# A diffusion-transformer layer: the opening of its first feed-forward block, with the adaptive normalisation's affine step on another engine and the first loads, fillers and small jobs in another order

### What does this kernel compute?

```python
def modulate(h, shift, scale):
    return h * (1 + scale) + shift

def swiglu(h, w_gate, w_up, w_down):
    return (jax.nn.silu(h @ w_gate) * (h @ w_up)) @ w_down

def ffn_sublayer(t, shift, scale, gate, norm_g, w_gate, w_up, w_down):
    h = modulate(rms_norm(t, norm_g), shift, scale)
    return t + gate * (MACARON_WEIGHT * swiglu(h, w_gate, w_up, w_down))

# in the layer (D_MODEL 1024, D_FF 2816, DEPTH 1)
    ml = jnp.split((jax.nn.silu(c) @ ada_w[i] + ada_b[i])[:, None, :], N_MOD, axis=-1)
    mc = jnp.split((jax.nn.silu(c_ctx) @ ada_w[i] + ada_b[i])[None, None, :], N_MOD, axis=-1)
    x = ffn_sublayer(x, ml[0], ml[1], ml[2], ffn1_norm[i], ffn1_w_gate[i], ffn1_w_up[i], ffn1_w_down[i])
    ctx = ffn_sublayer(ctx, mc[0], mc[1], mc[2], ffn1_norm[i], ffn1_w_gate[i], ffn1_w_up[i], ffn1_w_down[i])
    # then the mixer (an S5 scan and chunked linear attention), a second ffn_sublayer, a final norm
```

### Which lines change?

The affine step (scale and shift) of the eight `h` tiles moves from ACT to DVE: before, ACT made `h_hi` with it, and DVE made it a second time for `h_lo`; after, DVE makes it once, ACT rounds a copy to `h_hi`, and DVE subtracts. Weight unit 1 is loaded ahead of the first quarter of `ada_w`. POOL's split of unit 2 waits until two tiles of `h_lo` are there. The matmuls of the first two tiles go tile by tile (hi, then lo) rather than hi of both, then lo of both. Five instead of three plain normalised tiles are made ahead of the first quarter. There are 25 filler matmuls instead of 10. `s5_roots` and `s5_powers` move from the third and fourth tile of the first segment to the opening, the two first `ada_add` go behind the last quarter, and `ada_row` and `cs_wide` get another place in SBUF.

```diff
--- before.py
+++ after.py
@@ -125,7 +125,7 @@
 LAST_BANKS = (4, 6, 2, 0)
 FFN2_JOBS = SEG0_JOBS + KD * (PAIRS - 1) + len(LAST_ORDER)
 HT = NL // 2
-PLAIN = 3
+PLAIN = 5
 QUARTERS = 4
 QW = D // QUARTERS
 HK = KD // 2
@@ -541,8 +541,8 @@
     ada_q = [[place(f"ada_q{b}_{g}", [P, KD, QW], F32, at=quarter_at[b][g]) for g in range(2)] for b in range(3)]
     squares = place("squares", [P, 6, D], F32, at=scratch_at)
     scaled = place("scaled", [P, KD, NT], F32, at=scratch_at)
-    ada_row = place("ada_row", [P, 2, 2 * QW], F32, at=scratch_at + 40 * KB)
-    cs_wide = place("cs_wide", [P, KD, STRIP], F32, at=scratch_at + 44 * KB)
+    ada_row = place("ada_row", [P, 2, 2 * QW], F32, at=ada_at + 4 * ADA_RING * D)
+    cs_wide = place("cs_wide", [P, KD, STRIP], F32, at=ada_at + 4 * ADA_RING * D + 4 * KB)
 
     def quarter_tile(g, q):
 
@@ -953,8 +953,8 @@
                     sp.dma_start(quarter_tile(g, q)[:, :, :], ada_cols_src[:, :, c:c + QW]).then_inc(ada_here0[g][q], 16)
 
             first_unit(0)
+            first_unit(1)
             quarter(0)
-            first_unit(1)
             first_unit(2)
             quarter(1)
             sp.wait_ge(row_made, 2)
@@ -1204,6 +1204,8 @@
                     for v in range(part.useg):
                         n = units + part.units + v
                         pool.wait_ge(w_here[n % 4], i * (4 * part.useg) + 16 * (n // 4 + 1))
+                        if fresh and n == 2:
+                            pool.wait_ge(h_ok, 2)
                         if not fresh or n >= 4:
 
                             user = js.gu(v - 4) if v >= 4 else js.jobs - KD + 2 * v + 1
@@ -1361,15 +1363,17 @@
             spread_roots()
             wait_read(pe, JOB["open"])
             wait_read(pe, JOB["ffn1"])
+            keep_busy(8)
             pe.wait_ge(cond_ok, 1)
             row_products(0, 1)
             keep_busy(3)
             turn_rows(0, (1,))
+            keep_busy(6)
             row_products(0, 0)
             keep_busy(2)
             pe.wait_ge(cond_ok, 3)
             turn_rows(0, (0,))
-            keep_busy(5)
+            keep_busy(8)
 
             def s5_side(i, v, j):
 
@@ -1551,12 +1555,8 @@
                     if joint:
                         joint_start(0)
                         joint_start(1)
-                        for k in range(2):
-                            for v in range(2):
-                                joint_hi(v, k)
-                        for k in range(2):
-                            for v in range(2):
-                                joint_lo(v, k)
+                        joint_step((0, 1), 0)
+                        joint_step((0, 1), 1)
                         row_products(1, 1)
                         row_products(1, 0)
                         joint_start(2)
@@ -2238,9 +2238,7 @@
                     act.activation(ada_row[:, q % 2, c], lat(JOB["open"])[:, c], ACT.Copy).then_inc(row_ok, 1)
                 for k in (2 * q, 2 * q + 1):
                     act.wait_ge(xn_ok, k + 1)
-                    for t, v in ((slice(0, NL), 0), (slice(NL, NT), 1)):
-                        ins = act.activation(h_hi[:, k, t], scaled[:, k, t], ACT.Identity, scale=amul[:, 0, k, v:v + 1], bias=mod[:, k, v:v + 1])
-                    ins.then_inc(h_hi_ok, 1)
+                    act.activation(h_hi[:, k, :], scaled[:, k, :], ACT.Copy).then_inc(h_hi_ok, 1)
                 if q == 1:
                     s5_trig()
 
@@ -3270,10 +3268,6 @@
                         if q == 0 and part.segs == 0:
                             for k in ((2, 3, 4), (5, 6), (7,), ())[f_]:
                                 ada_add(ADA_START, k)
-                            if f_ == 2:
-                                s5_roots()
-                            if f_ == 3:
-                                s5_powers()
                         if part.side:
                             j = js.side(2 * f_ + 1)
                             if f_ + 1 < SEG:
@@ -3445,15 +3439,15 @@
                     dve.sem_inc(slot_read[JOB["open"] % 4], 1)
                     quarter_scale(q).then_inc(cols_ok, 1)
                     dve.wait_ge(cols_ok, 1)
-                dve.sem_inc(xn_ok, 2)
+                for k in (2 * q, 2 * q + 1):
+                    for t, v in ((slice(0, NL), 0), (slice(NL, NT), 1)):
+                        last = TS(scaled[:, k, t], scaled[:, k, t], amul[:, 0, k, v:v + 1], mod[:, k, v:v + 1], ALU.mult, ALU.add)
+                    last.then_inc(xn_ok, 1)
 
             def quarter_low(q):
 
                 for k in (2 * q, 2 * q + 1):
                     dve.wait_ge(h_hi_ok, k + 1)
-                    for t, v in ((slice(0, NL), 0), (slice(NL, NT), 1)):
-                        last = TS(scaled[:, k, t], scaled[:, k, t], amul[:, 0, k, v:v + 1], mod[:, k, v:v + 1], ALU.mult, ALU.add)
-                    link(last)
                     TT(h_lo[:, k, :], scaled[:, k, :], h_hi[:, k, :].bitcast(F32), ALU.subtract).then_inc(h_ok, 1)
 
             for t in range(6):
@@ -3481,11 +3475,13 @@
             quarter_low(1)
             quarter_mod(2)
             quarter_low(2)
-            ada_add(ADA_START, 0)
+            s5_roots()
             quarter_mod(3)
             quarter_low(3)
             dve.sem_inc(s5_in_used, 1)
-            ada_add(ADA_START, 1)
+            for k in range(2):
+                ada_add(ADA_START, k)
+            s5_powers()
             ffn(JOB["ffn1"], PARTS1, NT, 0, 0)
             norm_mixer()
 
```

### Where does the old version spend its time?

One profiled execution on the slowest core, in us unless ns is written; L12 is line 12 of the kernel. 1 busy time (PEld: TensorE's weight loads), 2 busy tenths in 40 slices (PEclk: granted clock), 3 DMA queues, 4 the chain that ended last, 5 costly groups with the idle time before them and its releaser, 6 DMA issues.

```text
span 1356.3 us, 21482 instructions
## 1 busy us (share of the span) xinstructions
PE 1335.7 (98%) x8556; PEld 1232.4 (91%) x8556; DVE 861.7 (64%) x1383; ACT 395.6 (29%) x750; POOL 650.0 (48%) x408
## 2 busy tenths in 40 slices
PE   6899999999999999999999999999999999999998
PEld 5799999999999999998888888888898999999997
DVE  5687368568656556427656649836768765555666
ACT  4310010210210110124735321122132555544455
POOL 3164443543543534442732346636567455655554
PEclk9999999999999999999999999999999999999999
DMA  9553353454345245223222479484736233344322
GB/s 318 170 172 81 118 159 114 126 138 135 111 131 157 84 126 173 65 55 109 79 63 52 118 213 254 149 266 162 215 96 203 63 94 94 104 117 114 102 74 83
DMA packets 242798, 178.18 MB, mean 131 GB/s; under 512 B 33288, under 2 KB 219916, under 8 KB 242700
## 3 DMA queue, kind: packets, MB, share of 16 engines
q1 hardware_dynamic: 222640, 145.78, 37.7%
q10 hardware_dynamic: 20060, 31.04, 7.0%
HBM read 156.93 MB, written 19.86 MB: 130 GB/s over the span
## 4 chain that ended last, share of the span: by engine, by line
PE 96%; DVE 2%; ACT 1%; ACTq 1%; issue 0%; DVEq 0%
PE ps L1274 48%; PE ps L1635 14%; PE ps L2040 13%; PE ps L2099 7%; PE ps L1285 1%; PE ps L1913 1%; PE ps L1529 1%; PE ps L1480 1%; PE ps L2126 1%; PE ps L1950 1%; PE ps L1738 1%; PE ps L1317 1%; PE ps L1775 1%; PE ps L1536 0%; ACT squares L2196 0%; PE ps L1861 0%
## 5 line engine op out<-in xcount | busy, mean ns | idle before, releaser
L1177 POOL TENSOR_SCALAR w_hi<-w_raw 128x1024 fp32r<-128x1024 f32 x128 | 152.8, 1194 | 532.0 <-PE ps L1274 280.4
L1180 POOL TENSOR_TENSOR w_lo<-w_raw,w_hi 128x1024 fp32r<-128x1024 f32 x128 | 325.0, 2539 | 10.7
L1274 PE MATMUL ps<-h_hi,w_lo 128*128 128x384 f32 (+2 forms) x984 | 287.4, 351 | 0.0
L1274 PE MATMUL ps<-h_hi,w_hi 128*128 128x384 f32 (+2 forms) x984 | 283.0, 346 | 0.0
L1274 PE MATMUL ps<-h_lo,w_hi 128*128 128x384 f32 (+2 forms) x984 | 282.9, 346 | 0.0
L1274 PEld LDWEIGHTS ps<-h_hi,w_lo 128*128 128x128 f32 x984 | 175.9, 188 | 15.0 <-issue 4.3
L1274 PEld LDWEIGHTS ps<-h_lo,w_hi 128*128 128x128 f32 x984 | 177.8, 188 | 10.4
L1274 PEld LDWEIGHTS ps<-h_hi,w_hi 128*128 128x128 f32 x984 | 177.5, 188 | 10.7
L1252 POOL TENSOR_TENSOR w_lo<-w_raw,w_hi 128x512 fp32r<-128x512 f32 x90 | 115.6, 1297 | 104.7 <-ACT w_hi L2672 103.0
L2923 DVE SCALAR_TENSOR_TENSOR ada_acc<-ada_w,cs,ada_acc 128x1024 f32<-128x1024 f32 x70 | 110.7, 1615 | 8.2 <-DMA ada_w<-in_ada_w_dram 6.1
L2040 PE MATMUL ps<-h_hi,w_hi 128*128 128x256 f32 x360 | 102.0, 283 | 0.0
(11 more groups left out here) (452 smaller groups left out, 2648.9 us busy)
## 6 DMA issues: line engine op xcount, KB each, us to landing
w_raw<-in_ffn_w_gate_dram SPq DMA_DIRECT2D x44, 512.0 KB, 4.9
w_raw<-in_ffn_w_up_dram SPq DMA_DIRECT2D x44, 512.0 KB, 4.1
w_raw<-in_ffn_w_down_dram SPq DMA_DIRECT2D x44, 512.0 KB, 4.0
ada_w<-in_ada_w_dram ACTq DMA_DIRECT2D x32, 512.0 KB, 3.9
w_raw<-in_w_in_dram SPq DMA_DIRECT2D x32, 512.0 KB, 4.1
ada_w<-in_ada_w_dram SPq DMA_DIRECT2D x24, 512.0 KB, 4.0
ada_q<-in_ada_w_dram SPq DMA_DIRECT2D x8, 1024.0 KB, 11.0
c_scr<-cp ACTq DMA_DIRECT2D x16, 288.0 KB, 3.6
```

What stands on the lines that cost most here:

```text
L1177: pool.tensor_scalar(w_hi[:, s, 0:cols], w_raw[:, s, 0:cols], 1.0, 1.0, ALU.mult, ALU.mult)\
L1180: pool.tensor_tensor(w_lo[:, s, 0:cols], w_raw[:, s, 0:cols], w_hi[:, s, 0:cols].bitcast(F32), ALU.subtract).then_inc(w_split, 1)
L1274: last = pe.matmul(mv[2], st, mv[part], start=(first and q == 0), stop=(n == len(terms) - 1 and q == 2))
```

### What were the times without the change?

| what | value |
|---|---|
| time, median of 3 | 1358.0 us (1357.83 to 1359.31) |
| profiled execution: its own time | 1358.0 us |
| profiled execution: span of the trace | 1356.3 us |
| PE busy | 1335.7 us, 98% |
| PEld busy | 1232.4 us, 91% |
| DVE busy | 861.7 us, 64% |
| POOL busy | 650.0 us, 48% |
| ACT busy | 395.6 us, 29% |
| PE in the chain that ended last | 96% |
| mean DMA rate | 131 GB/s |

### What did the forecast say?

PE was taken to bound the kernel, its opening bound by chains through DMA, DVE, ACT and POOL. Terms of 2.3 and 1 to 2 us, plus half of 1.5 us of clock, gave 1353.7 us, 8 in 10 between 1351.2 and 1356.6.

### What happened to the run time?

New time over old: 1.0062, so slower.

The changed kernel took 1366.53 us (median, 1366.18 to 1369.76) against 1358.65 us before: slower by a factor of 1.0062, 95% interval 1.0045 to 1.0081. The profiled execution took 1365.19 us with a span of 1363.5 us, 7.2 us more than the span before.

The account below looks back on a forecast made before the run.

Parts of the forecast that it names:

- The S5 jobs and ada_add move within DVE's slack and save PE nothing: Moved DVE jobs: they fit in about 3.6 us of DVE idle time near 66 us, with no gain for PE.
- The gain should survive to the end: After the opening: PE, busy 98% of the span and hardly waiting from about 45 us, keeps what the opening wins.
- a possible gain of 1.5 us: Row products at 44.47 us: with shorter waits the clock dip may vanish, up to 1.5 us more, counted half.
- The rival that was named: POOL's late split and S5 jobs delay later h tiles, PE idles, its clock falls: 3 us net, 1361 us; slower 0.04.
- its first term: Opening: first two h_lo tiles ready near 29, PE at row products near 31.3 instead of 33.65 us: minus 2.3 us.
- The second term: Next quarter's chain, which held PE until 42.03 us: two plain tiles fewer, less POOL's slowing of DVE, win 1 to 2 us.

### Why was the prediction wrong?

The measured change was plus 7.9 us, where minus 4.3 us was forecast. The main cause is one step: the vector engine's small S5 jobs (`s5_powers`) were put ahead of the first gated product, beside a weight split on POOL, and the wait of PE that follows from it brought its clock down to 1.2 GHz. With this one call put back to its old place, behind the fourth tile of the first segment, the kernel took 1354.92 instead of 1366.53 us.

1. **"The S5 jobs and ada_add move within DVE's slack and save PE nothing": this failed, and it decided the outcome.** The slack read from the trace was 3.6 us of DVE idle time near 66 us. `s5_powers` needs 6.0 us alone, which the kernel before showed at 118 us, and it took 14.6 us in its new place, because POOL was splitting weight units from 65 to 76 us. The kernel before had shown this lengthening on the neighbouring S5 jobs too: one 128x64 instruction of `s5_roots` took 2.43 us at 107.09 us, beside a weight split, and 0.23 us in the changed kernel without one. The first gated product slid from 70.0 to 78.4 us, and behind it stands the chain of `ada_add`, which accumulates the modulation vectors that PE sums at the end of the first segment. The chain ended 1.8 us late (104.4 instead of 102.6 us), PE came 4.2 us sooner (101.1 instead of 105.35 us), and the slack between them had been 2.8 us. PE stood for 3.3 us, then ran at half clock until 123.5 us. With `s5_powers` alone put back, the otherwise unchanged new kernel was 11.6 us faster, at 1354.92 us. With the S5 and ada_add order alone moved in the old kernel, it took 1370.76 us, 12.3 us more.

2. **"The gain should survive to the end": it did not, through the move of point 1 and not because PE came sooner.** A PE that is busy 98% of the time still has appointments with other engines. With `s5_powers` back, PE came to this one 2.9 us sooner and the chain of `ada_add` 2.3 us sooner, as both follow from the same opening; 2.1 us of slack were left, and the gain survived. With the S5 jobs moved in the old kernel, PE came no sooner and still stood for 5.5 us.

3. **The clock was priced only as a possible gain of 1.5 us.** It was the larger part of the loss. With the wait filled by matmuls the clock stayed at 1.00 and the kernel took 1360.04 us instead of 1366.53 us, though the fillers ran 2.2 us past the end of the wait. By the timeline, the slow clock cost 8.0 us (6.8 around the sums and 1.2 in the products behind them) and the standing still 3.5 us, together about the 11.6 us that putting `s5_powers` back saves.

4. **The rival that was named had the right suspects and the wrong place and size.** It had the late split and the S5 jobs delay the later `h` tiles, for some 3 us net. In the trace those tiles were in time: `s5_roots` ran between 52.9 and 55.8 us, PE did not wait there, and the harm came later, at 101 us.

5. **The opening, forecast at 3.3 to 4.3 us and up to 1.5 us of clock, gave 4.2 us in the trace of the changed kernel and 3.5 us in time** (1358.45 less 1354.92 us, with `s5_powers` back). That the sum came near was partly luck, since its first term failed and others made up for it.

   - PE was to reach the second quarter's row products 2.3 us sooner, and reached them at 33.88 us, 0.2 us later than before. The pair of `h_lo` tiles did come sooner (31.2 instead of 32.7 us, though not near 29, and 0.9 us each once POOL was held back). But the first `h_hi` matmul came at 29.52 us and not at the forecast 27.1. The load order moved the first row products from 18.52 to 19.81 us, 1.3 us against a forecast of 1.1, as the run with `s5_powers` put back and the old fillers shows; the new fillers, which the sum put at nothing, moved them on to 21.43 us. With the old fillers the first `h_hi` matmul still came only at 29.83 us, with the clock at half.
   - The second term, 1 to 2 us, gave 2.8 us, from 33.88 to 41.88 us against 33.65 to 44.47 us. Of these, 1.5 us are idle time that the profile calls issue: with fewer plain tiles left behind the first quarter, a PSUM slot came free in time. Another 0.9 us is the wait for the next `h_lo` tile, which went with the second affine pass between `h_hi` and `h_lo`. Five plain tiles alone, in the old kernel, took 1357.42 us against 1358.88 us. The affine step was not moved alone, so its share is read from the trace and not shown by a run.
   - The other 1.5 us is the clock that did not dip at the next row products. It did not dip there in the profiles of the changed kernel, of the one with the wait filled and of the one with the split held back, and it did in the one with `s5_powers` put back.

The Trainium skill bears on point 1. Its page "SBUF — State Buffer" says in the section "Who interferes with whom" that a vector instruction with two SBUF inputs contends with a GpSimd instruction that reads SBUF, and in the section "SBUF: two separate sides" that the one that comes second is blocked for the whole of the other instruction. The trace agrees: POOL ran six instructions beside `s5_powers`, of 1.06, 2.50, 1.11, 2.52, 1.23 and 2.43 us, and just six of its vector instructions were long, with 1.17, 2.48, 1.02, 2.50, 1.26 and 2.60 us in that order, where alike ones took 0.3 to 0.4 us. With POOL's split held back until they were through, the whole of `s5_powers` took 5.6 us and the kernel 1355.12 us.

### What carries over to other kernels?

Price a moved job by what runs beside it in its new place, and by the number of its instructions: here each POOL instruction held up one vector instruction for its own length, so 21 short ones went from 6.0 to 14.6 us. When PE is made sooner, look up the slack of every later chain that it meets (here 2.8 us), and ask whether that chain comes sooner too: here it did, by 2.3 us for PE's 2.9, until jobs were put ahead of it. Count added fillers in the sum wherever PE has to finish them first. A wait can cost more than its length: here 3.3 us of it were followed by a slow clock that cost 8.0 us. Filling the wait with matmuls shows, and saves, the clock's part.

### What did the runs show of the hardware that was not expected?

After 3.3 us of standing still in a stretch that had been at full clock, the granted clock was still 1.00 for about 2 us after PE had resumed, and then 0.50 for about 17 us with PE busy throughout, until 123.5 us. After 5.5 us of standing still (the old kernel with the moved S5 jobs) it fell while PE still stood, and came back at about 129.5 us, 18 us after PE had resumed at 111.20. Windows of that kernel (length, busy us of PE, PEld, DVE, ACT and POOL, granted clock, DMA share, GB/s):

```profile
108.00:110.00 2.00, 0.00 (x0) 0.00 (x0) 2.00 (x1) 0.00 (x0) 2.00 (x2) 0.77 1.25 255
...
128.00:130.00 2.00, 2.00 (x9) 2.00 (x9) 0.65 (x2) 0.00 (x0) 0.60 (x1) 0.61 0.00 0
```

In both, it came back some 2 to 4 us after the last of the one-column sum matmuls that are mixed in there (begun at 119.2 and 127.3 us). Before, the same mix ran at 1.00. Whether the mix holds the clock down once it is low wasn't tried and stays open.

In the opening the dip is not the same in each execution: the row products of the third quarter took 1.93 us in the profile of the changed kernel and 2.84 us in that of the same opening with `s5_powers` put back, behind the same 1.3 us of waiting.
